# Joint attention's scores: one fp32 product per block of keys, or three f32r products of high and low parts

**Profiler page.** One profiled execution on the slowest core, in us unless ns is written; L12 is line 12 of the kernel. 1 busy time (PEld: TensorE's weight loads), 2 busy tenths in 40 slices (PEclk: granted clock), 3 DMA queues, 4 the chain that ended last, 5 costly groups with the idle time before them and its releaser, 6 DMA issues.

```text
span 2173.2 us, 30673 instructions
## 1 busy us (share of the span) xinstructions
PE 2145.1 (99%) x12586; PEld 1754.2 (81%) x12586; DVE 997.2 (46%) x1764; ACT 799.3 (37%) x1371; POOL 734.5 (34%) x339
## 2 busy tenths in 40 slices
PE   9999999999999999999999999999999999999999
PEld 8778888888889898888878888887886667886677
DVE  5664555541222333334465555345305673552672
ACT  6445333333333333334443333333225442334531
POOL 3116444455443333333174444443221002232102
PEclk9999999999999999999999999999999999999999
DMA  4103444432322222221034444322110001322002
GB/s 153 40 30 110 145 145 146 144 126 97 107 93 88 82 81 82 78 88 69 35 121 146 145 146 146 135 97 95 59 68 35 1 1 40 110 78 83 1 2 78
DMA packets 57659, 191.53 MB, mean 88 GB/s; under 512 B 8112, under 2 KB 11440, under 8 KB 57264
## 3 DMA queue, kind: packets, MB, share of 16 engines
q1 hardware_dynamic: 46128, 155.82, 20.6%
q10 hardware_dynamic: 11392, 33.75, 4.4%
HBM read 185.35 MB, written 2.10 MB: 86 GB/s over the span
## 4 chain that ended last, share of the span: by engine, by line
PE 88%; DVE 3%; ACT 1%; issue 1%; DVEq 1%; POOL 0%; ACTq 0%; POOLq 0%; DMA 0%
PE ps L180 21%; PE ps L181 21%; PE ps L182 21%; PE ps L2729 4%; PE ps L183 3%; PE ps L185 3%; PE ps L184 3%; PE ps L2761 2%; PE ps L2741 2%; PE ps L1105 2%; PE ps L1139 1%; PE ps L1121 1%; PE ps L2284 0%; PE ps L2250 0%; PE ps L2097 0%
## 5 line engine op out<-in xcount | busy, mean ns | idle before, releaser
L253 POOL TENSOR_TENSOR w_lo<-w_raw,w_hi 128x1024 fp32r<-128x1024 f32 x282 | 682.0, 2419 | 1332.2 <-ACT w_hi L170 1318.0
L170 ACT ACTIVATE w_hi<-w_raw 128x1024 fp32r<-128x1024 f32 x284 | 300.3, 1058 | 539.3 <-DMA w_raw<-in_wstream 539.0
L180 PE MATMUL ps<-h_hi,w_hi 128*128 128x512 f32 x1168 | 464.0, 397 | 2.7 <-DVE w_lo L295 1.8
L182 PE MATMUL ps<-h_hi,w_lo 128*128 128x512 f32 x1168 | 455.0, 390 | 0.0
L181 PE MATMUL ps<-h_lo,w_hi 128*128 128x512 f32 x1168 | 455.0, 390 | 0.0
L180 PEld LDWEIGHTS ps<-h_hi,w_hi 128*128 128x128 f32 x1168 | 219.3, 188 | 50.7 <-DVE w_lo L295 2.0
L182 PEld LDWEIGHTS ps<-h_hi,w_lo 128*128 128x128 f32 x1168 | 219.3, 188 | 46.0
L181 PEld LDWEIGHTS ps<-h_lo,w_hi 128*128 128x128 f32 x1168 | 219.5, 188 | 43.3 <-issue 0.7
L183 PE MATMUL ps<-w_hi,h_hi 128*128 128x256 f32 x416 | 116.6, 280 | 0.0
L185 PE MATMUL ps<-w_hi,h_lo 128*128 128x256 f32 x416 | 115.5, 278 | 0.0
L184 PE MATMUL ps<-w_lo,h_hi 128*128 128x256 f32 x416 | 115.5, 278 | 0.0
(11 more groups left out here) (362 smaller groups left out, 4019.5 us busy)
## 6 DMA issues: line engine op xcount, KB each, us to landing
w_raw<-in_wstream SPq DMA_DIRECT2D x283, 512.0 KB, 3.2
f0mod_rows<-in_wmod ACTq DMA_DIRECT2D x24, 512.0 KB, 4.6
f1mod_rows<-in_wmod ACTq DMA_DIRECT2D x24, 512.0 KB, 4.6
dvS<-dvE SPq DMA_DIRECT2D x64, 32.0 KB, 2.5
out<-x SPq DMA_DIRECT2D x8, 256.0 KB, 3.2
x<-in_x SPq DMA_DIRECT2D x3, 512.0 KB, 6.9
l_dft<-in_dft ACTq DMA_DIRECT2D x4, 384.0 KB, 4.2
l_wuq<-in_wuq ACTq DMA_DIRECT2D x2, 768.0 KB, 6.1
```

The lines of the kernel that those rows point to most:

```text
L170: self.A.activation(self.slot(self.w_hi, n), self.slot(self.w_raw, n), ACT.Copy).then_inc(self.w_high, 1)
L180: T.matmul(out, wh, ah, start=start, stop=False)
L182: return T.matmul(out, wl, ah, start=False, stop=stop)
L253: G.tensor_tensor(c.slot(c.w_lo, n), c.slot(c.w_raw, n), c.slot(c.w_hi, n).bitcast(F32), ALU.subtract).then_inc(c.w_low, 1)
```

**Old kernel.**

| what | value |
|---|---|
| time, median of 3 | 2172.48 us (2170.53 to 2172.78) |
| profiled execution: own time, span | 2174.57 us, 2173.2 us |
| busy over the span | PE 2145.1 us (99%), DVE 997.2, ACT 799.3, POOL 734.5 |
| units of the first layer, 1700 to 1800 us | PE 96.97 us busy, DVE 72.84, ACT 39.21, POOL 0.00, granted clock 1.00 |
| units of the second layer, 2050 to 2118 us | PE 68.00 us busy, DVE 51.17, ACT 25.71, POOL 0.00, granted clock 1.00 |
| start of the units, 1690 to 1700 us | PE 9.12 us busy, granted clock 0.83 |
| scores of the second layer's 32 units, first to last record | 2031.4 to 2118.4 us |
| row maximum (L2803), 72 units | 66.7 us busy; DVE idle before it 20.9 us, 20.3 of it for the scores |

**Task.**

```python
def _attend(q, k, v):
    s = jnp.einsum('bqhd,bkhd->bhqk', q, k).astype(jnp.float32) * (A_QK ** -0.5)
    p = jax.nn.softmax(s, axis=-1).astype(v.dtype)
    return jnp.einsum('bhqk,bkhd->bqhd', p, v)

def second_block(x, c, ctx, ...):
    y = ctx
    for l in range(DEPTH):                      # DEPTH = 2
        ...
        fy, gy, qy, ky, vy, ay = _branches(hy, *params, None)
        fx, gx, qx, kx, vx, ax = _branches(hx, *params, rope)
        k_all = jnp.concatenate([ky, kx], axis=1)            # 768 keys
        v_all = jnp.concatenate([vy, vx], axis=1)
        ox = _blocked_attention(qx, k_all, v_all) * jax.nn.silu(ax)   # _attend in blocks of 128 queries
        x = x + gate[:, None, :] * (jnp.concatenate([fx, gx, ox], axis=-1) @ w_out[l])
        if l < DEPTH - 1:
            oy = _attend(qy, ky, vy).reshape(b, y.shape[1], A_WIDTH) * jax.nn.silu(ay)
            y = y + gate_c * (jnp.concatenate([fy, gy, oy], axis=-1) @ w_out[l])
    return x
```

**Modification.** In both layers the scores of a head become `q_hi·k_hi + q_lo·k_hi + q_hi·k_lo`, all f32r, accumulated in PSUM. The high part of the keys is made by ACT (`keys_high`, 96x768 per head, eight per layer), the low part by DVE for heads 0 to 3 and by POOL for heads 4 to 7. POOL splits the queries for each head of each unit (`split_query`: a multiply by ones into f32r, a drain, a subtraction, 96x128 each), into four rotating `q_hi` buffers. `keys_high(0)` and `keys_high(1)` stand inside the last two jobs on ACT, and `keys_low(0)` and `keys_low(1)` on DVE; the rest come at the head of the units. In the second layer each of the first two units' scores is issued one step earlier or at the same step with a looser wait; in the first layer unit 0 waits for the evacuation of the last job but one instead of the last, and unit 1 comes after the last transposes. Some buffers move, and the high and low parts of the attention's output (`o_hl`) lie interleaved in the place of `q_lo`.

```diff
...
@@ -1706,10 +1707,16 @@
...
         self.wukv = c.rows[:, 0:1024]
-        self.work = [at(f"work{i}", [P, A_HEADS, A_QK], (ub, ub + ALLT * 4, ua + 4096)[i]) for i in range(3)]
+        self.k_hi = [at(f"k_hi{i}", [A_QK, 4, ALLT], (ua, ub)[i], F32R) for i in range(2)]
+        works = [at(f"work{i}", [P, A_HEADS, A_QK], (ub, ub + ALLT * 4, ua + 3 * ALLT * 4)[i]) for i in range(3)]
+        turn = (NT + self.nt + 2) % 3
+        self.work = [works[(i - turn) % 3] for i in range(3)]
         c.offset = stage1
...
         self.qT = c.ctx(L + "qT", [A_QK, A_HEADS, ALLT])
+        self.k_lo = at("k_lo", [A_QK, A_HEADS, ALLT], c.offset - 2 * A_HEADS * ALLT * 4, F32R)
+        self.q_lo = at("q_lo", [A_QK, A_HEADS, ALLT], c.offset - A_HEADS * ALLT * 4, F32R)
+        self.o_hl = at("o_hl", [P, A_HEADS, ALLT], c.offset - A_HEADS * ALLT * 4, F32R)
         self.vS = c.ctx(L + "vS", [P, NT, A_HEADS * A_V])
...
@@ -2262,14 +2269,14 @@
...
                 self.project(i)
-            if i == self.nj + 1:
-
+            if i >= self.nj:
+                s = i - self.nj
                 if self.turn_bank(self.nj - 1) == self.job_bank(self.nj - 1):
-                    T.wait_ge(e.copied_out.h, self.co0 + self.nj - 2)
-                else:
-                    T.wait_ge(e.evacuated.h, self.ev0 + self.nj)
-                self.joint.scores(0)
-                self.joint.scores(1)
+                    T.wait_ge(e.copied_out.h, self.co0 + self.nj - 3 + s)
+                    self.joint.scores(s)
+                elif s:
+                    T.wait_ge(e.evacuated.h, self.ev0 + self.nj - 1)
+                    self.joint.scores(0)
             j = i - 2
...
@@ -2283,6 +2290,8 @@
...
             ins.then_inc(e.heads_turned.h, 1)
+        if self.turn_bank(self.nj - 1) != self.job_bank(self.nj - 1):
+            self.joint.scores(1)
...
@@ -2333,14 +2342,19 @@
...
                          scale=self.gcol[0:A_QK, w_:w_ + 1]).then_inc(e.copied_out.h, 1)
+            if i >= self.nj - 2:
+                self.joint.keys_high(i - self.nj + 2)
             if j == self.nj - 2:
...
     def vector_heads(self):
+        c, e = self.c, self.e
         for i in range(1, self.nj):
             self.finish_job(i)
+            if i >= self.nj - 2:
+                self.joint.keys_low(c.V, e.keys_low, i - self.nj + 2)
             if i + 1 < self.nj:
...
@@ -2403,6 +2417,9 @@
...
             G.tensor_tensor(wr, wr, self.rtmp[:, :, :], ALU.add).then_inc(e.turned_q.h, 1)
+            if t == TT - 2:
+                self.joint.split_query(0)
+        self.joint.gpsimd()
...
@@ -2441,8 +2458,9 @@
...
                 c.T.wait_ge(self.e.out_low.h, self.joint.lo0 + self.nt)
+            hi, lo_ = (self.m_hi[:, k, :], self.m_lo[:, k, :]) if k < 4 else (self.o_hl[:, 2 * k - 8, :], self.o_hl[:, 2 * k - 7, :])
             ins = c.mm3(c.flat(bank, at, nn), c.w_hi[:, b, k * P:(k + 1) * P], c.w_lo[:, b, k * P:(k + 1) * P],
-                        self.m_hi[:, k, lo:lo + nn], self.m_lo[:, k, lo:lo + nn], k == 0, k == KT - 1)
+                        hi[:, lo:lo + nn], lo_[:, lo:lo + nn], k == 0, k == KT - 1)
         return ins
...
@@ -2656,6 +2675,10 @@
...
             self.lows.setdefault(norm + 1 + (step < n), []).append(b)
+        self.heads = [(i, b, hd + s) for i, (b, hd, heads) in enumerate(self.units) for s in range(heads)]
+        end = c.nc.alloc_sbuf_tensor_at(L + "q_hi", [P, 2, P], F32R, offset=layer.tables_end + 256)
+        row = c.nc.alloc_sbuf_tensor_at(L + "q_hi_row", [P, 2, P], F32R, offset=c.row_end - 2 * P * 4)
+        self.q_hi = [row[0:A_QK, 0, :], row[0:A_QK, 1, :], end[0:A_QK, 0, :], end[0:A_QK, 1, :]]
         self.prob = [at(f"prob{i}", spare + i * ALLT * 4) for i in range(3)]
...
@@ -2715,7 +2740,10 @@
...
         b, hd, heads = self.units[i]
-        T.wait_ge(e.copied_out.h, self.y.co0 + NT + b + 1)
+        last = self.exps[i] - 1
+        T.wait_ge(e.queries_split.h, self.qs0 + last + 1 + min(max(last - 3, 0), 4))
+        if i < 4:
+            T.wait_ge(e.keys_low.h, self.kl0 + hd + 1)
         if i >= 2:
...
@@ -2725,10 +2753,44 @@
...
             cut = [(CTX * s, hd + s, SEQ, CTX) for s in range(2)]
-        for lo, head, k0, n in cut:
-            ins = T.matmul(c.flat(2 * (i % 2), lo, n), self.y.qT[:, head, self.cols(b)],
-                           self.y.kT[:, head, k0:k0 + n], start=True, stop=True)
+        for s, (lo, head, k0, n) in enumerate(cut):
+            q_hi = self.q_hi[(last - (heads - 1) * (1 - s)) % 4]
+            q_lo, out = self.y.q_lo[:, head, self.cols(b)], c.flat(2 * (i % 2), lo, n)
+            k_hi, k_lo = self.y.k_hi[head // 4][:, head % 4, k0:k0 + n], self.y.k_lo[:, head, k0:k0 + n]
+            T.matmul(out, q_hi, k_hi, start=True, stop=False)
+            T.matmul(out, q_lo, k_hi, start=False, stop=False)
+            ins = T.matmul(out, q_hi, k_lo, start=False, stop=True)
         ins.then_inc(e.scored.h, 1)
+
+    def keys_high(self, head):
+
+        c, e, y = self.c, self.e, self.y
+        c.A.wait_ge(e.copied_out.h, y.co0 + NT)
+        c.A.activation(y.k_hi[head // 4][:, head % 4, :], y.kT[:, head, :], ACT.Copy).then_inc(e.keys_high.h, 1)
+
+    def keys_low(self, engine, done, head):
+
+        engine.wait_ge(self.e.keys_high.h, self.kh0 + head + 1)
+        engine.tensor_tensor(self.y.k_lo[:, head, :], self.y.kT[:, head, :], self.y.k_hi[head // 4][:, head % 4, :].bitcast(F32),
+                             ALU.subtract).then_inc(done.h, 1)
+
+    def split_query(self, x):
+
+        c, e, y, G = self.c, self.e, self.y, self.c.G
+        i, b, head = self.heads[x]
+        raw, hi = y.qT[:, head, self.cols(b)], self.q_hi[x % 4]
+        G.wait_ge(e.copied_out.h, y.co0 + NT + b + 1)
+        if x >= 4:
+            G.wait_ge(e.scored.h, self.sc0 + self.heads[x - 4][0] + 1)
+        G.tensor_tensor(hi, raw, c.ones[0:A_QK, :], ALU.mult)
+        G.drain()
+        G.tensor_tensor(y.q_lo[:, head, self.cols(b)], raw, hi.bitcast(F32), ALU.subtract).then_inc(e.queries_split.h, 1)
+
+    def gpsimd(self):
+        for x in range(1, len(self.heads)):
+            if 4 <= x < 8:
+                self.keys_low(self.c.G, self.e.queries_split, x)
+            self.split_query(x)
...
@@ -2779,8 +2841,12 @@
...
         for i in range(self.n + 7):
+            if i == 0:
+                self.keys_low(self.c.V, self.e.keys_low, 2)
             if i < self.n:
                 self.max(i)
+            if i == 1:
+                self.keys_low(self.c.V, self.e.keys_low, 3)
             if 2 <= i < self.n + 2:
...
@@ -2840,13 +2906,15 @@
...
         c.V.wait_ge(e.out_high.h, self.hi0 + self.order.index(b) + 1)
-        c.V.tensor_tensor(y.m_lo[:, 4:8, self.cols(b)], self.gt[self.kind(b)], y.m_hi[:, 4:8, self.cols(b)].bitcast(F32),
+        c.V.tensor_tensor(y.o_hl[:, 1:8:2, self.cols(b)], self.gt[self.kind(b)], y.o_hl[:, 0:8:2, self.cols(b)].bitcast(F32),
                           ALU.subtract).then_inc(e.out_low.h, 1)
...
         for i in range(self.n + 6):
+            if 0 < i <= 4:
+                self.keys_high(3 + i)
             if 0 < i < self.n:
...
@@ -2867,7 +2935,7 @@
...
         c.A.wait_ge(e.normed.h, self.no0 + self.order.index(b) + 1)
-        c.A.activation(y.m_hi[:, 4:8, self.cols(b)], self.gt[self.kind(b)], ACT.Copy).then_inc(e.out_high.h, 1)
+        c.A.activation(y.o_hl[:, 0:8:2, self.cols(b)], self.gt[self.kind(b)], ACT.Copy).then_inc(e.out_high.h, 1)
...
```

More of the change, by code:

```diff
@@ L120, in __init__ @@
         self.rows = sb("rows", [P, SEQ + ALLT])
+        self.row_end = nc.sbuf_base
         self.RB1, self.RB = self.rows[:, 0:SEQ], self.rows[:, SEQ:SEQ + ALLT]
@@ L2602, in __init__ @@
         self.turned, self.copied, self.summed_v = count("j_turned"), count("j_copied"), count("j_summed_v")
+        self.keys_high, self.keys_low, self.queries_split = count("keys_high"), count("keys_low"), count("queries_split")
         self.v_out, self.tokens_ready, self.turned_q = count("v_out"), count("tokens_ready"), count("queries_turned")
@@ L2670, in __init__ @@
         self.in0, self.sp0, self.ga0 = e.inverse.take(self.blocks), e.spread.take(self.blocks), e.gated.take(self.blocks)
+        self.kh0, self.kl0 = e.keys_high.take(A_HEADS), e.keys_low.take(4)
+        self.qs0 = e.queries_split.take(len(self.heads) + 4)
         self.no0, self.hi0, self.lo0 = e.normed.take(self.blocks), e.out_high.take(self.blocks), e.out_low.take(self.blocks)
```

**Forecast.** TensorE was taken to bound the kernel where the change acts. A gain of 18.7 us less 6.5 us of added work left about 12 us gained: 2160 us predicted, range 2153 to 2169.

**Effect.** The kernel needs nearly the same time, 0.44% more.

The changed kernel takes 2181.78 us (median of four, 2180.52 to 2183.75) against 2172.53 us: ratio 1.0044, 95% interval 1.0029 to 1.0058. It is slower by 9.3 us, where 12 us less had been forecast. Its mean granted clock of TensorE was 0.997. The other three executions of the changed kernel had 0.992 to 0.994 and took 2181.6 to 2183.8 us, so its middle time holds some lower clock that the trace read here does not show.

The account below looks back on a forecast made before the run.

Parts of the forecast that it names:

- So time taken from the score matmuls comes off the end almost whole: Both layers' units: TensorE busy 97 of 100 and 68.0 of 68 us, so cheaper scores gain 18.7 us.
- The price of the matmuls: One unit's scores on PE: fp32 1.31 us, three f32r passes 1.02; 0.27 us taken as saved.
- The added work at the starts: Key and query splits at each layer's first units: charged 1.5 us in the first layer, 2.5 in the second.
- The single durations: Splits at the starts: about 0.9 us per key copy or DVE subtraction, about 1.8 us per POOL key split.
- fill part of it: First layer's start: earlier scores fill part of an idle of 1.8 us; in the second layer little.
- for DVE and POOL lagging PE now and then: Charge of 2.5 us for DVE and POOL falling behind PE at times.
- The way to be slower that was named: Units stay at 2.7 us, each start costs 4 us more: 2180 us; slower by any way had chance 0.06.
- DVE and POOL disturbing each other: In the units: the two engines disturb each other, so units stay at their old 2.7 us; part of 2180 us case.
- Its lowered clock: At both layers' starts: each costs 4 us more at a lowered clock, part of the 2180 us case.

**Why the prediction was wrong.**

**The main cause.** The kernel became 9.3 us slower because making the high and low parts costs 15.3 us at the starts of the two layers' attention, while the cheaper score matmuls give back only 6.2 us. Both numbers come from one kernel: the three f32r passes put alone into the kernel before, with no splits and the old order of issue, took 2166.5 us against 2172.7 us, and the full change took 2181.8. Of the 15.3 us the key splits are most: without them the changed kernel took 2169.5 us, 12.3 less; without the query splits 2176.0 us, 5.8 less.

Below, "pace" is the distance from one unit's first score matmul to the next unit's, and a layer's "start" runs from its last projections to unit 4 (units count from 0).

**"So time taken from the score matmuls comes off the end almost whole" was the step that failed for the gain.** It rested on TensorE being busy for 97 of 100 us. The forecast was 0.27 us a unit and 18.7 us in all; the pace fell by 0.10 us in the first layer and 0.09 in the second, 5.9 us over the units counted. The price of the matmuls was nearly right. With DVE's copy of the turned probabilities cut from 0.96 to 0.42 us in both kernels, a pair of units in the second layer took 5.51 us with fp32 scores (1.95 + 3.56) and 5.02 with f32r (1.71 + 3.31), 0.25 a unit. What was missed is a second limit of the same length. All units turn their probabilities through one place in PSUM: transposes 0.87 us, copy by DVE 0.96, and 0.14 to the next transposes, 2.0 us, while PE's own transposes and fp32 scores filled 1.95 of it. In three of four units without value products PE's shorter work bought nothing at all; in three of four units with them it bought 0.17 us of 3.56 or 3.99. From unit 6 on, f32r scores gained 0.11 and 0.10 us a unit with the full copy and 0.21 and 0.24 with the short one. The share of busy time could not show the limit, since a matmul's record runs on past its work: in the changed kernel PE stood about 0.26 us ahead of those transposes and counted as busy for most of it. The loop was readable before the change, from the end of DVE's copy and the next transposes' start: 2090.28 and 2090.42.

**The added work at the starts was listed in the right places and priced too low.** The forecast was 1.5 us for the first layer and 2.5 for the second; from the last projections to unit 4 they took 4.1 and 6.3 us more. The single durations were right (key copy on ACT 0.83 us, subtraction on DVE 0.94 to 1.21, on POOL 1.80 to 1.87). What went wrong was to charge them as if they stood side by side. They form chains in program order. In the last two jobs ACT's key copy stands ahead of the square root, and DVE's subtraction ahead of the sum that this root needs, so DVE scales the last job later. DVE's next two subtractions stand ahead of the first maximum, which came at 1695.3 instead of 1692.5 us (0.9 us of this was there before the start). ACT's key copies for heads 3 and 4 stand ahead of the second exponential, for which unit 3 waited 1.4 us. ACT reaches head 4's high part so late that POOL idles 7.8 us and then spends about 2.8 us per head. Unit 4 of the first layer waited 2.8 us for this, although it works on heads 0 and 1: its own query splits stand behind the keys of heads 4 and 5 in POOL's order. In the second layer the scores that were moved ahead wait 4.8 us for POOL, and with them the transposes behind them. In the first layer the earlier scores were to "fill part of it", of the idle time; unit 0 did start 1 us sooner behind the last projections than before, but that came to nothing, since unit 1 came 4.2 us behind it instead of 1.4. Moving the first query split one job earlier gave 1.4 us, inside the spread, because the next unit's split then held PE for 4.4 us.

**The 2.5 us "for DVE and POOL lagging PE now and then" was too much for the steady part.** With and without all splits the pace is nearly the same (2.67 and 2.76 against 2.65 and 2.75 us).

**The way to be slower that was named** ("the units stay at their old 2.7 us, while each start costs 4 us more at a lowered clock", 2180 us) came near the time and had 6 chances in 100. Part of that is luck: the pace did fall, and the starts cost 10.4 us and not 8. Its picture of why the pace would stay, DVE and POOL disturbing each other, was not what held it back. Its lowered clock is seen in part. In the profiled execution, the shortest, both starts had a granted clock of 0.92 in both kernels. The other three executions of the changed kernel had a mean clock of 0.992 to 0.994 against its 0.997, and took 1.1 to 3.2 us more. The trace of the kernel with the query split moved, at 0.994, has 0.82 and 0.84 at the starts; the passes alone had 1.00 there. So a few of the 15.3 us are clock, an estimate from these times, and the rest is the waits themselves.

**Ruled out:** a loss at each change between number formats in the direction that looked suspicious. In the changed kernel 0.38 us pass between the start of the last f32r matmul and the fp32 transposes; with the short copy 0.12 us.

**Left open:** 1.5 us of the 6.0 between the two profiled executions lie outside the units; how much of the 15.3 us belongs to the changed order of the first scores, since every kernel with splits has it; and how much exactly to the clock.

**What to carry to other kernels.**

Before counting on a saving on the busiest engine, look for loops of the same length beside it: take each buffer with a single place and add up write, read and hand-over; where the sum equals the engine's own time per turn, making that engine faster buys nothing in that turn (here 2.0 us stayed 2.0 us). The Trainium skill's Perfetto Trace Analysis, section Optimization Strategy, says that the same gap repeating on the engine that should be saturated can mean too few SBUF or PSUM buffers; this trace agrees, but the gap must be read from the distances between starts (0.38 us against 0.12), as the busy share was 98%. And price a preparation at the head of a stage as a chain through the engines' program order, not by its durations: look for work that waits only because it stands behind other work in that order, as unit 4's query splits did.

**What the runs showed of the hardware.**

- An fp32 unit of 96 x 768 scores held PE for 1.31 us, three f32r passes over it for 1.14 us (2090.41 to 2091.55). The pitches were 0.23 us for 512 columns and 0.12 for 256, but 0.31 to 0.32 for the first f32r matmul behind fp32 transposes; from f32r to fp32 there was no extra (0.12). The fp32 transposes ahead of f32r scores held PE for 0.63 us, ahead of fp32 scores for 0.71, so the first f32r matmul's extra comes back there.
- DVE and POOL slowed each other where both combined two SBUF operands: two POOL multiplications of 128x128 took 1.41 us beside DVE's subtraction of 96x768, and 0.86 at 1685.56, beside a DVE sum with one operand; POOL's 96x128 subtraction took 0.98 instead of 0.45, DVE's 96x768 up to 1.21 instead of 0.94. The Trainium skill's GPSIMD Engine Reference, section Specifications, says that GpSimd shares its SBUF interfaces with VectorE and that the two contend when DVE's instruction has two SBUF inputs; the trace agrees. In the steady part it did not show in the time.
